# Reordering rows, columns and finishes between expert pairs, and the last chunks of a mixture-of-experts layer

**Trace summary.** The page is one execution under the profiler, slowest core; times in us unless marked ns, Lnnn a source line. Parts: engine busy times, 40 slices in busy tenths (PEclk is TensorE's granted clock), DMA queues, the critical chain, the costliest instruction groups (busy, mean ns, idle before and its releaser), DMA issues.

```text
span 1116.8 us, 13003 instructions
## 1 busy us (share of the span) xinstructions
PE 1017.4 (91%) x5176; PEld 589.2 (53%) x5176; DVE 381.9 (34%) x1104; ACT 233.8 (21%) x605; POOL 90.5 (8%) x101
## 2 busy tenths in 40 slices
PE   5999999999998899889898998899999989988886
PEld 3344644455465566556544647536455656555552
DVE  3123720345155332222224216547226332222215
ACT  3112620245011000000012216537211100000012
POOL 2000000000101111111101000000100011111110
PEclk9999999999999999999999999999999999999999
DMA  9522106955328999999999120013634899999994
GB/s 330 188 104 76 76 2 188 212 240 211 97 94 289 417 420 420 421 419 392 375 355 329 75 75 1 11 76 151 232 113 162 311 420 421 418 422 418 416 354 169
DMA packets 63262, 276.41 MB, mean 248 GB/s; under 512 B 12635, under 2 KB 17227, under 8 KB 38619
## 3 DMA queue, kind: packets, MB, share of 16 engines
q1 hardware_dynamic: 53088, 256.95, 59.9%
q0 software_dynamic: 10112, 18.61, 4.8%
HBM read 261.94 MB, written 29.39 MB: 261 GB/s over the span
## 4 chain that ended last, share of the span: by engine, by line
PE 65%; DMA 20%; DVE 8%; issue 3%; ACT 2%; POOL 2%; SPq 0%; DVEq 0%; ACTq 0%; POOLq 0%
DMA expert_rows<-K,small 18%; PE bank L836 13%; PE bank L926 10%; PE bank L1049 9%; PE bank L848 9%; PE bank L867 5%; PE bank L1064 4%; DVE K L1777 4%; PE bank L878 3%; PE bank L894 2%; PE bank L1072 2%; PE bank L1236 2%; POOL K L675 2%; PE bank L960 1%; ACT P L1362 1%
## 5 line engine op out<-in xcount | busy, mean ns | idle before, releaser
L836 PE MATMUL bank<-hnT,W 128*128 128x512 f32 x336 | 146.8, 599 | 0.8 <-ACT hnT L1328 0.8
L836 PEld LDWEIGHTS bank<-hnT,W 128*128 128x128 f32 x336 | 64.1, 192 | 81.6 <-issue 80.6
L1049 PE MATMUL bank<-W,PT 128*64 128x256 f32 x640 | 81.4, 396 | 25.7 <-DVE PT L1758 25.7
L1064 PE MATMUL bank<-D,PT 128*64 128x512 f32 x416 | 101.6, 592 | 2.3 <-DVE K L1777 2.3
L1753 DVE SCALAR_TENSOR_TENSOR PT<-bank,small,PT 128x256 f32<-128x256 f32 x32 | 15.5, 484 | 207.9 <-PE bank L1049 207.9
L1777 DVE SCALAR_TENSOR_TENSOR K<-K,small,bank 128x512 f32<-128x512 f32 x64 | 45.0, 745 | 114.0 <-DMA expert_rows<-K,small 71.8
L1049 PE MATMUL bank<-W,cst 128*64 128x256 f32 x640 | 78.1, 383 | 0.0
L1049 PEld LDWEIGHTS bank<-W,PT 128*64 128x64 f32 x640 | 53.8, 141 | 42.8 <-issue 29.9
L867 PE MATMUL bank<-K,Q 128*128 128x256 f32 (+3 forms) x256 | 70.5, 417 | 6.1 <-ACT K L1347 3.5
L848 PE MATMUL bank<-W,hnT 128*128 128x512 f32 (+2 forms) x256 | 71.4, 439 | 0.0
L1362 ACT ACTIVATE P<-P,nm 128x256 f32<-128x256 f32 (+3 forms) x128 | 68.3, 535 | 14.6 <-DVE nm L1545 14.2
(11 more groups left out here) (245 smaller groups left out, 1406.2 us busy)
## 6 DMA issues: line engine op xcount, KB each, us to landing
D<-in_moe_w_down SPq DMA_DIRECT2D x48, 1024.0 KB, 18.4
W<-in_moe_w_gate SPq DMA_DIRECT2D x40, 1024.0 KB
W<-in_moe_w_up SPq DMA_DIRECT2D x40, 1024.0 KB
hnT<-in_moe_w_down SPq DMA_DIRECT2D x12, 1024.0 KB, 16.0
W<-in_e_w_in SPq DMA_DIRECT2D x5, 2048.0 KB
expert_rows<-K SPq DMA_DIRECT2D x2, 4096.0 KB, 34.5
V<-in_moe_w_gate SPq DMA_DIRECT2D x6, 1024.0 KB
Q<-in_moe_w_gate SPq DMA_DIRECT2D x6, 1024.0 KB
```

The source lines that it names most:

```text
L836: last = nc.tensor.matmul(b[:, :], w[:, k, 128 * fb:128 * fb + 128], hnT[:, k, :], start=(k == 0), stop=(k == KD - 1))
L1049: last = nc.tensor.matmul(bank[b][at, 0:256], XT[k // 4][:, k % 4, at], w[:, 256 * k:256 * k + 256], start=(k == 0), stop=(k == KD - 1))
L1064: last = nc.tensor.matmul(bank[5 + half][at, :], hT[:, 128 * c + 64 * a:128 * c + 64 * a + 64], d[:, col:col + 512], start=(c == 0), stop= ...
```

**Old kernel.**

| | before |
|---|---|
| median of 3 runs | 1118.73 us (1117.38 to 1121.48) |
| profiled execution | 1118.73 us, its span 1116.8 us |
| TensorE matmul busy | 1017.4 us, 91% |
| VectorE busy | 381.9 us, 34% |
| ScalarE busy | 233.8 us, 21% |
| GpSimd busy | 90.5 us, 8% |
| granted clock of TensorE, mean | 0.984 |

**Task.**

```python
def reference(x, ...):
    h = x
    for layer in range(2):
        hn = rmsnorm(h, attn_norm[layer])
        h = h + (even_mixer if layer % 2 == 0 else odd_mixer)(hn, ...)
        h = h + hierarchical_moe(rmsnorm(h, ffn_norm[layer]), ...)   # 32 experts, each 1024 -> 256 -> 1024
    return rmsnorm(h, final_norm)
# an expert: (silu(t @ w_gate) * (t @ w_up)) @ w_down, scaled by the token's gate
```

**Change tried.** Six things change. Both on TensorE and on VectorE, the next pair's rows are turned to columns ahead of the finish of the pair before, not behind it. The transposes after layer 0 use two sets of banks by turns. The chunks of the last two pairs come in another order (`late_order`), and chunks 1 and 2 change places in their banks. One late product stands between the two halves of the last down product. TensorE sums the rows of chunks 2 and 3 of layer 1 as well, where VectorE added them. The first latent projection waits for three added chunks instead of two.

```diff
--- before.py
+++ after.py
@@ -275,8 +275,9 @@
         late_tok = small[:, 514:516]
         token_row = flatQ[:, 0:512]
         late_hot = flatQ[:, 3072:4096].rearrange("p (j t) -> p j t", j=2)
-        late_bank = [(0, 1), (7, 6), (2, 3), (4, 5)]
-        summed = [(1, 2), (1,)]
+        late_bank = [(0, 1), (2, 3), (7, 6), (4, 5)]
+        late_order = [(0, 1, 3, 2), (0, 1, 2, 3)]
+        summed = [(1, 2), (1, 2, 3)]
         tab_init = Xg[2][:, 0:512].bitcast(i32)
 
 
@@ -813,11 +814,11 @@
 
                 pe.wait_ge(s_hn, C + c + 1)
                 for half in range(2):
-                    if c:
-                        pe.wait_ge((s_ntA, s_ntV)[half], C + c)
+                    if c >= 2:
+                        pe.wait_ge((s_ntA, s_ntV)[half], C + c - 1)
                     for kk in range(4):
                         k = 4 * half + kk
-                        last = nc.tensor.transpose(bank[half][:, 128 * kk:128 * kk + 128],
+                        last = nc.tensor.transpose(bank[2 * (c % 2) + half][:, 128 * kk:128 * kk + 128],
                                                    hn_row[:, c, 128 * k:128 * k + 128], ident)
                     last.then_inc(s_nt, 1)
 
@@ -1116,14 +1117,12 @@
                     if p == 0:
                         weights_to_slots(lay)
                     ups(p)
+                    if p + 1 < NP:
+                        rows_to_columns(p + 1)
                     if p:
                         finish(p - 1)
-                    else:
-                        rows_to_columns(1)
                     pe.wait_ge(s_hid, base + p + 1)
                     hidden_transposes().then_inc(s_ht, 1)
-                    if 0 < p < NP - 1:
-                        rows_to_columns(p + 1)
 
             def last_pair(lay):
 
@@ -1133,12 +1132,12 @@
                     pe.wait_ge(*slot[3])
                 pe.wait_ge(s_ye, NP * lay + NP - 1)
                 down(0, hT, [slot[1] for slot in tiles])
+                late_product(lay, LATE[0], 0)
                 pe.wait_ge(s_dlast, 32 * (lay + 1))
                 down(1, hT, [slot[1] for slot in tiles]).then_inc(s_y, 1)
-                late_product(lay, LATE[0], 0)
-                late_product(lay, LATE[0], 2)
-                for c in range(C):
-                    if c % 2:
+                late_product(lay, LATE[0], 1)
+                for c in late_order[lay]:
+                    if c >= 2:
                         pe.wait_ge(s_ye, NP * (lay + 1))
                         late_product(lay, LATE[0], c)
                     last = late_product(lay, LATE[1], c)
@@ -1196,7 +1195,7 @@
 
             def latent_rows(c):
                 if c == 0:
-                    pe.wait_ge(s_yadd, 2)
+                    pe.wait_ge(s_yadd, 3)
                 pe.wait_ge(s_ntA, 4 + c + 1)
                 pe.wait_ge(s_ntV, 4 + c + 1)
                 project_rows(*odd_cols(0, "oT"), 0, 512, 1, [c])
@@ -1331,7 +1330,7 @@
             def norm_out_second(c):
                 act.wait_ge(s_nt, 2 * C + 2 * c + 1)
                 nc.scalar.activation(hnT[:, 0:4, 128 * c:128 * c + 128],
-                                     bank[0][:, :].rearrange("p (k t) -> p k t", k=4), ACT.Copy)\
+                                     bank[2 * (c % 2)][:, :].rearrange("p (k t) -> p k t", k=4), ACT.Copy)\
                   .then_inc(s_ntA, 1)
 
             def next_group():
@@ -1514,7 +1513,7 @@
             def norm_out_second(c):
                 dve.wait_ge(s_nt, 2 * C + 2 * c + 2)
                 nc.vector.tensor_copy(hnT[:, 4:8, 128 * c:128 * c + 128],
-                                      bank[1][:, :].rearrange("p (k t) -> p k t", k=4)).then_inc(s_ntV, 1)
+                                      bank[2 * (c % 2) + 1][:, :].rearrange("p (k t) -> p k t", k=4)).then_inc(s_ntV, 1)
 
             def next_group():
                 g = group[0]
@@ -1796,10 +1795,10 @@
                     dve.wait_ge(s_sil, base + p + 1)
                     dve.wait_ge(s_gu, base + p + 1)
                     hidden(slice(0, 128), wtab[:, p:p + 1], s_hid)
+                    if p + 1 < NP:
+                        columns_out(p + 1)
                     if p:
                         finish(lay, p - 1)
-                    if p + 1 < NP:
-                        columns_out(p + 1)
                     if p == 1:
                         records(lay)
                     if 1 <= p <= 4:
@@ -1848,7 +1847,7 @@
                 def add_late(c):
                     if c in summed[lay]:
                         dve.wait_ge(s_yld[c], 32 * (lay + 1))
-                    dve.wait_ge(s_late, C * lay + c + 1)
+                    dve.wait_ge(s_late, C * lay + late_order[lay].index(c) + 1)
                     for half in range(2):
                         part = h[:, c, 512 * half:512 * half + 512]
                         ins = nc.vector.tensor_tensor(part, bank[late_bank[c][half]][:, :], part, ALU.add)
@@ -1870,10 +1869,8 @@
                     norm_chunk(2, 3)
                     norm_out_second(3)
                 else:
-                    add_row(2)
                     add_late(2)
                     norm_chunk(4, 1)
-                    add_row(3)
                     add_late(3)
                     norm_chunk(4, 2)
                     norm_chunk(4, 3)
```

**Forecast.** A new loop of finish, gather, transposes and down product was to bound the expert pairs at 14.5 us: some 19 us added, about 2 us per layer regained, some +14 us, so 1133 us, range 1121 to 1147.

**Effect.** The edit cost 5.1% of the run time.

The changed kernel takes 1176.49 us (median of 4 runs, 1173.72 to 1180.67) against 1120.11 us for the kernel before in the same comparison. The ratio is 1.0509 with a 95% interval of 1.0468 to 1.055. It is slower by 56 us, where the forecast was 1133 us and at most 1147 us. The profiled executions have spans of 1180.2 us after and 1116.8 us before. The one after took 1182.19 us, more than any of its four other runs, so the spans lie 63 us apart where the medians lie 56 us apart.

A forecast was written before the change was run, and what follows sets the result against it.

The forecast's parts named there:

- a new loop would close: Expert pairs: finish, gather, transposes and down product close a loop within one pair, about 14.5 us against 13.73 us; slower 0.80.
- the gather had about two pairs of time before: Expert pairs, kernel before: the gather of the next pair's rows was said to have about two pairs of time.
- The length of the loop: Expert pairs: 1.67 us to gather issue, 8.1 us to landing, 1.06 us transposes, 3.63 us down product, together about 14.5 us.
- The clock was left in the range: TensorE in the expert pairs: the longer stall may lower its granted clock now and then; covered only by 1121 to 1147 us.
- 19 us there: Expert pairs: 0.75 us more a pair, for 13 pairs in each of two layers, some 19 us.
- The gains at the ends: After the finish of pair 13: last gates no longer wait for columns, so 14.3 us shrink by about 2 us per layer.
- a gain of 1 to 2 us for banks and adds: Second transpose banks and shorter VectorE adds gain 1 to 2 us; two more TensorE row sums eat about as much.
- The way to the other side: Expert pairs: gathers land in under 7.3 us, the scatter stays the loop at 13.5 us, time 1110 us; faster 0.12.

**Why the prediction was wrong.**

The main cause of the slowdown is a loop through the gather. The new order makes TensorE transpose the rows of pair p+1 before the down product of pair p-1, and those rows are only fetched once pair p-2 is finished. With this order alone put into the kernel before, it took 1181.92 us. With this order alone taken out of the changed kernel it took 1119.98 us, 1.002 of before. With the wait for the gather taken away in layer 1 only, that layer's 14 first finishes took 179.1 us in place of 210.7 us and the kernel 1146.09 us.

**That a new loop would close, and that it makes the kernel slower: right.** The prediction named finish, gather, transposes, down product. The chain of waits of the changed kernel is this one. The scatter, which had paced the pairs at 13.73 us, dropped out of it. One remark was wrong, that the gather had about two pairs of time before. In the kernel before, the gather of pair 13 of layer 1 was issued here (GpSimd's timeline):

```profile
1032.79 1.02 POOL L675 DMA_INDIRECT K<-rows,small  x1 [10.86 <-DVE K L1777]
```

The transposes of its rows began at 1044.10 us, 11.3 us later, which is less than one pair. The down product of 3.63 us and the hidden transposes stood before them then. At the place of that down product, which began at 1040.20 us, the transposes would have come 7.4 us behind the gather's issue, while the gather's median is 8.1 us: an estimate from these rows of why the new order makes TensorE wait.

**The length of the loop, put at 14.5 us: this is the step that failed.** The terms were 1.67 us to the gather's issue, 8.1 us to its landing, 1.06 us of transposes and 3.63 us of down product. A usual step measured 16.84 us: 1.68, 8.70, 1.80 and 4.58 us, and 0.08 us between them. Of the 2.3 us missing, 0.6 us is the gather. On the loop gathers took 8.0 to 9.4 us, 8.8 us on average. In the same two stretches of the kernel before, their medians were 8.3 and 8.1 us, so the forecast's 8.1 us was fair for them, and why they land later here stays open. About 1.7 us is TensorE's clock. The transposes and the down product were priced at the high level. But they now stand right behind a wait of some 3 us (in layer 1, 34.1 us in 11 waits), and the granted clock was 0.91 over the stretch, against 0.96 and 0.98 before. Their matmuls start slow, as this timeline of TensorE in the changed kernel shows (start us, us, engine, line, operation, idle before it and what ended it):

```profile
1003.78 1.97 PE L1039 MATMUL bank<-cst,K 128*128 128x128 f32 x8 [3.29 <-DMA K<-rows,small]
1005.68 1.12 PE L1065 MATMUL bank<-D,PT 128*64 128x512 f32 x1
1005.69 1.12 PE L1065 MATMUL bank<-hnT,PT 128*64 128x512 f32 x1
```

TensorE idled 3.29 us for the gather. Then eight transposes took 1.97 us, where they took 1.06 us in the kernel before, and the first two 128x512 matmuls lasted 1.12 us each, and others 0.59 us a little later. Of the two levels of the clock, 1.2 and 2.4 GHz, the lower fits a doubled duration. The view by windows agrees: the first 3 us behind this wait have a granted clock of 0.52, where the transposes and the down product of the pair before have 1.00 (the third figure from the end).

```profile
988.20:993.10 4.90, 4.85 (x25) 2.20 (x26) 1.35 (x3) 0.00 (x0) 0.00 (x0) 1.00 1.02 429
1003.70:1006.70 3.00, 2.92 (x12) 1.97 (x14) 1.39 (x2) 0.00 (x0) 0.00 (x0) 0.52 1.03 429
```

In 20 of the 22 pairs with such a wait, transposes and down product took 6.3 to 7.7 us together, against 4.7 us before. In the other two, one in each layer, they took 1.16 and 3.61 us, and their steps were 14.95 and 14.93 us. So where the clock stayed high, the forecast of 14.5 us was off by under 0.5 us, of which 0.3 us is the longer gather. The Trainium skill, "TensorE: Matmul & The Clock Gate", section "HAM oscillation — how this bites in real kernels", describes a kernel whose TensorE is slowed in each DMA wait and so starts every tile slow. The trace agrees in those 20 pairs and not in the other two: 34.1 us of such waits in layer 1, and matmuls that are busy 176.6 us in place of 157.9 us.

That the clock carries this part of the loss was tried. With six needless matmuls in the wait, the changed kernel's span fell from 1180.2 to 1155.8 us, the mean granted clock rose from 0.961 to 0.99, and the transposes and the down product behind it in layer 1 went back to 0.9 to 1.2 and 3.6 us.

**The clock was left in the range: this was the error of judgement.** The prediction said that the longer stall "may" lower the clock now and then. The loop had to stall TensorE in nearly every pair, since a loop of 14.5 us left it over 2 us idle beside its own work, which is 12.2 us in the steps without a wait, and the slowed work lies on the loop itself. By their measured lengths, eleven steps with a wait in each of two layers, of 17.0 us on average in place of 13.9 us, come to 67 us. Two steps a layer were shorter than before, by 1.7 us each, which gives back 7 us. That makes 60 us, and the two stretches from finish 0 to finish 13 did grow by 60.4 us together. The prediction had 19 us there.

**The gains at the ends: half right, and too small to matter.** The last down product does come 1.8 us sooner behind finish 13 (12.5 in place of 14.3 us). But with the order of the pairs put back and everything else kept, the kernel was at 1.002 of before (1.0001 to 1.0039). So the late products, the banks and the added row sums bring nothing together; in the last tail they cost about 2 us (31.7 in place of 29.5 us from the last down product's start to the end). The forecast had a gain of 1 to 2 us for banks and adds, eaten again by the row sums; no run took the banks or the adds by themselves.

**The way to the other side, gathers that land in under 7.3 us: seen in four steps only.** Gathers did land in 3.6 to 5.4 us where little else was being moved, and those steps took 12.2 us. But 22 steps were not like that. The Trainium skill, "DMA: Bandwidth & Descriptors", section "Latency and other measured facts", ties the fixed cost of a DMA to the load on HBM. The trace agrees in direction, with 4.3 us at 75 GB/s and 9.0 us at 410 GB/s of all traffic.

What the change was after was there to be had: columns ahead of the finish on VectorE, with the transposes left behind the down product (and put ahead of the hidden transposes), took 1109.79 us, 0.9915 of before (0.9891 to 0.9939).

**What to carry to other kernels.**

Before work is moved ahead in an engine's queue, find the event that frees its input's buffer, and read from the trace how much time lies between that event and the new place; if the moved work now stands in front of that event's successor, its whole latency becomes the step. Price what stands behind a new wait on TensorE at the lower clock as well, and give a DMA that comes onto the loop some room above its median: here 8.8 us for 8.1. A move on two engines can be split: here VectorE's half gave 0.9%, and with TensorE's transposes ahead of the down product as well the kernel was over 5% slower than before.

**What the runs showed of the hardware.**

- Filling a wait of some 3 us with matmuls that nobody reads made the whole kernel 24 us shorter by its span, though TensorE's busy time rose from 1056.1 to 1093.4 us.
- A gather of 128 rows took 9.0 us from issue to landing where the DMA engines moved 410 GB/s in all, and 4.3 us where they moved 75 GB/s.
- Already in the kernel before, such a slow start came behind waits of less than 2 us: the half gate product at 472.62 us, behind a wait of 1.85 us, took 3.45 us, where the one at 458.89 us, behind 1.43 us, took 1.95 us. Yet the one at 1075.14 us, behind 3.11 us, took 1.95 us too. In the changed kernel two waits of 2.70 us were followed by a down product of 5.30 us (at 972.78 us) and of 3.61 us (at 989.41 us). So the length of the last wait alone does not tell whether the clock falls.
